# Attention on eight cores: every second group of values leaves PSUM through ScalarE instead of VectorE

## The chip, the cores and the metric

The kernel runs on all eight cores of one Trainium2 chip. Each core works on one quarter of the positions of one of the two batch entries and exchanges nothing with the others. The metric is device time in microseconds of the slowest core.

## What is computed

One encoder layer. Its middle part, which matters here, is attention with compressed keys and values:

```python
kv = (rms_norm(c_kv, kv_norm_g) @ w_ukv).reshape(B, S, N_HEADS, QK_NOPE + V_DIM)
k_nope, v = kv[..., :QK_NOPE], kv[..., QK_NOPE:]
k = rms_norm(jnp.concatenate([k_nope, k_pe], axis=-1), k_head_g)      # then RoPE on the last 64
def attend(q_blk):
    s = jnp.einsum('bqhd,bkhd->bhqk', q_blk, k).astype(jnp.float32) * scale
    p = jax.nn.softmax(s, axis=-1).astype(v.dtype)
    return jnp.einsum('bhqk,bkhd->bqhd', p, v)
```

B is 2, the sequence S is 8192, there are 8 heads with 128 plain and 64 rotary dimensions, and values have 128 dimensions. Before attention stand a norm and the input projection, beside it a gated branch, and behind it a merge with gates, an output projection, a norm and a gated MLP with a convolution of width 3.

## The kernel before, in words

Each core has 2048 queries and all 8192 keys of its batch entry. It goes through phases: the compressed keys (`kvnT`), the queries, a short piece for two neighbouring positions, attention, the gated branch, the merge, and the MLP. The order of the work is written out by hand for every engine, and semaphores tie the engines together.

**Blocks and steps.** Attention is a sequence of 16 blocks, two for each of the 8 heads h (`b = 2h` and `2h + 1`, 1024 queries each). A block has 64 steps, one for each 128 keys; n counts steps over all blocks, `kt = n % 64` those of a block. In a step TensorE makes the scores of 128 keys by 1024 queries in a pair of PSUM banks (`scores`, L710 to L715), ScalarE takes the exponential of the pair into one of six buffers `Pb` (L1177, a 128x1024 ACTIVATE), and TensorE multiplies it with the values (`values_1`, L730 and L731, and `values_2`, L739 and L740) into PSUM banks 4 and 5. VectorE adds the exponentials of two steps at a time to a running sum (`add_pair`, L1475, a 128x2048 addition in f32). All ACTIVATEs stand at L1008 in the profile and all such additions at L1269, since helpers issue them.

**Groups.** A head's keys and values are made from the compressed ones while the head before is being worked on, in 16 groups of 512 keys. `make_1` and `make_2` (L748 to L771) leave a group's keys in one bank and its values in the bank beside it. Then `k_out` on ScalarE copies the keys to `KT` (L1149) and `v_out` on VectorE copies the values to `VV` (L1463), both 128x512 from f32 in PSUM to bf16. `GEN_AT` names the steps at which groups are made. For head 0, groups 0 to 3 come before the first step and the others every 4 steps. For each later head, groups 0 to 7 stand at kt = 8, 14, 22, 28, 36, 42, 50 and 56 of the block `2h - 1`, and groups 8 to 15 at kt = 0, 6, 14, 20, 28, 34, 42 and 48 of the block `2h`. So an odd-numbered group comes three pairs of steps after the even one before it, and the next even one four pairs later. With i = 16h + g, i and g are odd together. Blocks with an odd number are called odd blocks below, and the last of them, block 15, makes nothing.

**The ring.** Three pairs of banks (`RING`) are handed out in turn to the scores of a step ("s"), a group ("g") or the sum over partitions ("b"). `slot_free` makes TensorE wait until the user three turns before is done with its pair: a step when its exponential is done (`p_exp`), a group when both copies are done (`k_ev` and `w_ev`), a sum when ScalarE has taken its logarithm (`p_ln`). For a group made at step n, the scores of step n + 5 take over its pair.

**At a block's start.** VectorE folds the running sum (`fold`), takes one half of the block's output out of PSUM (`take_b`, L1487), and begins a new sum with a copy (L1472). ScalarE takes the other half (`take_a`). The first `values_1` of the new block waits for both. At kt = 6 TensorE sums over partitions (`sums`, L775 and L776), ScalarE makes the inverse with a logarithm and an exponential (`inverse`), and VectorE scales the output (`normalise`) after the pair of kt = 12.

**Further waits.** An exponential waits until its `Pb` buffer is free, thus for the addition of three pairs before (`p_acc`) and for TensorE. An addition waits for the addition before it (`p_acc`) and for the exponentials of its two steps. On ScalarE `k_out` of a group made at step n stands behind the exponential of step n + 2; on VectorE `v_out` stands ahead of the addition of steps n and n + 1.

Of the kernel before, what the change touches and what calls it, by code (L numbers as in the profile page):

```python
# [11 lines left out]
AF = mybir.ActivationFunctionType  # L12
# [80 lines left out]
def build():  # L93
# [35 lines left out]
    PB = [psum[:, i * 512:(i + 1) * 512] for i in range(8)]  # L129
    mem = Mem(big, CAP)  # L130

    def sem(name):
        return es.enter_context(nc.semaphore(name))
# [72 lines left out]
    VV = mem.alloc(S, BF16, "B")  # L206
# [90 lines left out]
    k_mm, k_ev, w_mm, w_ev = [sem(n) for n in ("k_mm", "k_ev", "w_mm", "w_ev")]  # L297
# [58 lines left out]
    def ring(kind, i):  # L356

        b = RING[TURN[(kind, i)] % 3]
        return b, b + 1
# [36 lines left out]
    def unit(si, x):  # L396

        return 2 * si + x + 8 * (si // NPAIR)

    def dunit(di):  # L400

        return 2 * NPAIR * (di // 8 + 1) + di
# [98 lines left out]
    def pe_prog(e):  # L501
# [182 lines left out]
        def slot_free(kind, i):  # L684

            u = TURN[(kind, i)]
            if u >= 3:
                was, j = USER[u - 3]
                if was == "s":
                    e.wait_ge(p_exp, j + 1)  # L690
                elif was == "g":
                    e.wait_ge(k_ev, j + 1)
                    e.wait_ge(w_ev, j + 1)
                else:
                    e.wait_ge(p_ln, j + 1)

        def scores(n):
            b, kt = divmod(n, 64)
            h, qb = divmod(b, 2)
            q0 = qb * 1024  # L700
            qa, qc, qx = slice(q0, q0 + 512), slice(q0 + 512, q0 + 1024), slice(qb * 512, (qb + 1) * 512)
            ks = slice(kt * 128, (kt + 1) * 128)
            ba, bb = ring("s", n)
            sa, sb = PB[ba], PB[bb]
            slot_free("s", n)
            if qb == 0 and kt % 4 == 0:
                i = 16 * h + kt // 4
                e.wait_ge(k_ev, i + 1)
                e.wait_ge(d_kx[i % 2], 32 * (i // 2 + 1))
            e.matmul(sa, lhsT=RT[LO, ks], rhs=QR[LO, h, qx], start=True, stop=False, skip_group_check=True)  # L710
            e.matmul(sb, lhsT=RT[HI, ks], rhs=QR[HI, h, qx], start=True, stop=False, skip_group_check=True)  # L711
            e.matmul(sa, lhsT=KT[LO, ks], rhs=QN[LO, h, qa], start=False, stop=False, skip_group_check=True)  # L712
            e.matmul(sb, lhsT=KT[HI, ks], rhs=QN[HI, h, qc], start=False, stop=False, skip_group_check=True)  # L713
            e.matmul(sa, lhsT=KX[LO, ks], rhs=QX[LO, h, qx], start=False, stop=True, skip_group_check=True).then_inc(p_sa, 1)  # L714
            e.matmul(sb, lhsT=KX[HI, ks], rhs=QX[HI, h, qx], start=False, stop=True, skip_group_check=True).then_inc(p_s, 1)  # L715

        def values_1(n):
            b, kt = divmod(n, 64)
            ks = slice(kt * 128, (kt + 1) * 128)
            first = kt == 0  # L720
            e.wait_ge(p_exp, n + 1)
            if first and n > 0:
                e.wait_ge(p_oca, b)
                e.wait_ge(p_oc, b)
            if b % 2 == 0 and kt % 4 == 0:
                e.wait_ge(w_ev, 16 * (b // 2) + kt // 4 + 1)
            if n % 2 == 0 and not first:
                e.wait_ge(p_v2a, n)
                e.wait_ge(p_pv, n)
            e.matmul(PB[4], lhsT=VV[LO, ks], rhs=Pb[n % NP][LO, 0:512], start=first, stop=False, skip_group_check=True).then_inc(p_v1a, 1)  # L730
            e.matmul(PB[5], lhsT=VV[HI, ks], rhs=Pb[n % NP][HI, 512:1024], start=first, stop=False, skip_group_check=True).then_inc(p_v1b, 1)  # L731
# [10 lines left out]
        def make_1(h, g):  # L742
            gs = slice(g * 512, (g + 1) * 512)
            bk, bv = ring("g", 16 * h + g)
            slot_free("g", 16 * h + g)
            inst = None
            for c in range(2):
                inst = e.matmul(PB[bk], lhsT=wkv[LO, c, h * 128:(h + 1) * 128], rhs=kvnT[LO, c, gs], start=(c == 0), stop=False, skip_group_check=True)  # L748
                if c == 1:
                    inst.then_inc(k_h1, 1)  # L750
                for j in (0, 1) if c == 0 else (2, 3):
                    kk = slice(g * 512 + j * 128, g * 512 + (j + 1) * 128)
                    for cc in range(2):
                        inst = e.matmul(PB[bv][:, j * 128:(j + 1) * 128], lhsT=kvnT[HI, cc, kk], rhs=wkv[HI, cc, 1024 + h * 128:1152 + h * 128], start=(j == 0 and cc == 0), stop=False, skip_group_check=True)
            inst.then_inc(w_h1, 1)
# [28 lines left out]
        for n in range(0, N_ALL, 2):  # L784
            if n in GEN_AT:
                make_1(*GEN_AT[n])
            if n in SUM_AT:
                slot_free("b", SUM_AT[n])
                sums(SUM_AT[n], *ring("b", SUM_AT[n]))
            if n + 3 < N_ALL:  # L790
                scores(n + 3)
            if n in GEN_AT:
                make_2(*GEN_AT[n])
            if n > 0:
                values_1(n - 2)
                values_1(n - 1)
            if n + 4 < N_ALL:
                scores(n + 4)
            if n > 0:
                values_2(n - 2)  # L800
                values_2(n - 1)
        values_1(N_ALL - 2)
        values_1(N_ALL - 1)
        values_2(N_ALL - 2)
# [155 lines left out]
        for si, (hf, j) in enumerate(STEPS):  # L960
# [3 lines left out]
            for x, vg in enumerate((1, 0)):  # L964
                u = unit(si, x)
                b = PR[u % 3]
# [20 lines left out]
            if j == NPAIR - 1:  # L987
                for f in range(8):
                    di = hf * 8 + f
                    u = dunit(di)  # L990
                    b = PR[u % 3]
# [14 lines left out]
    def act_prog(e):  # L1006
        def act(out, in_, func, **kw):
            return e.activation(out=out, in_=in_, func=func, **kw)  # L1008
# [137 lines left out]
        def k_out(h, g):  # L1146
            i = 16 * h + g
            e.wait_ge(k_mm, i + 1)
            act(KT[:, g * 512:(g + 1) * 512], PB[ring("g", i)[0]], AF.Identity).then_inc(k_ev, 1)  # L1149

        def inverse(b, ba):
# [13 lines left out]
        for g in range(4):  # L1165
            k_out(0, g)
        for n in range(N_ALL):
            b, kt = divmod(n, 64)
            h = b // 2
            ba, bb = ring("s", n)  # L1170
            e.wait_ge(p_sa, n + 1)
            e.wait_ge(p_s, n + 1)
            if n >= NP:
                e.wait_ge(p_pv, n - NP + 1)
                e.wait_ge(p_v2a, n - NP + 1)
                e.wait_ge(p_acc, (n - NP) // 2 + 1)
            act(Pb[n % NP], psum[:, ba * 512:(ba + 2) * 512], AF.Exp, scale=rstdk[:, kt * 8 + h:kt * 8 + h + 1]).then_inc(p_exp, 1)  # L1177
            if n - 2 in GEN_AT:
                k_out(*GEN_AT[n - 2])
            if b > 0 and kt == 2:  # L1180
                take_a(b - 1)
            if n - 3 in SUM_AT:
                inverse(SUM_AT[n - 3], ring("b", SUM_AT[n - 3])[0])
# [17 lines left out]
        for j in range(4):  # L1201
            for c in range(4):
                v_gelu(j + 1, c)
            for f in range(8):
                i = 1 + j * 8 + f
# [38 lines left out]
        for si, (hf, j) in enumerate(STEPS):  # L1244
            for x, vg in enumerate((1, 0)):
                cc = j + 22 * vg
                b = PR[unit(si, x) % 3]
# [9 lines left out]
    def dve_prog(e):  # L1257
# [201 lines left out]

        def v_out(h, g):  # L1460
            i = 16 * h + g
            e.wait_ge(w_mm, i + 1)
            e.tensor_copy(out=VV[:, g * 512:(g + 1) * 512], in_=PB[ring("g", i)[1]]).then_inc(w_ev, 1)  # L1463

# [31 lines left out]
        for g in range(4):  # L1496
            v_out(0, g)
        for n in range(0, N_ALL, 2):
            b, kt = divmod(n, 64)
            if n in GEN_AT:  # L1500
                v_out(*GEN_AT[n])
            if kt == 0 and b > 0:
                fold(b - 1)
                take_b(b - 1)
            add_pair(n)
            if n - 6 in SUM_AT:
                normalise(SUM_AT[n - 6])
# [132 lines left out]
        for si, (hf, j) in enumerate(STEPS):  # L1640
            li, ri = (1, 0) if hf == 0 else (2, 3)
            for x, vg in enumerate((1, 0)):
                cc = j + 22 * vg
                b = PR[unit(si, x) % 3]
# [15 lines left out]
            if j == NPAIR - 1:  # L1660
                for f in range(8):
                    di = hf * 8 + f
                    b = PR[dunit(di) % 3]
# [286 lines left out]
```

## Time and profile before

| | us |
|---|---|
| median of three runs | 2729.65 |
| the three runs | 2729.65, 2948.64, 2729.03 |
| the profiled execution, span of the slowest core (core 0) | 2732.7 |
| the profiled execution, spans of all cores | 2716.2 to 2732.7 |
| attention on core 0, first scores to the last block's `take_b` | 478.3 to 1835.8 |

For the profiled execution only its spans are known; no separate time of it is given beside them. One of the three runs is some 8% above the other two, which agree within 0.7 us. In the profile each group of instructions is named by line, engine, operation and operands. `big` is all of on-chip memory and `psum` all of PSUM. Two matmuls that use separate halves of TensorE's rows run beside each other, so their busy times overlap. An engine's instruction can start before the last one's recorded end, so durations and start-to-start distances differ; both are used below, and it is said which.

### The profile page before, as it was taken

Reading aid. Unit: us, or ns where it says so; the run is one execution under the profiler, and the core shown is the slowest. Engines: PE = TensorE matmul, PEld = TensorE weight load, DVE = VectorE, ACT = ScalarE, POOL = GpSimd, SP = SyncE. Lnnn points to the kernel's source line nnn. Section 1 sums busy time; section 2 is a strip of 40 time slices with the busy share of each in tenths; the row PEclk is TensorE's granted clock in tenths of the full one; section 3 lists DMA queues with packets and bytes.
Section 4 is the critical chain, followed back from the end, with each engine's and each line's share of the span. In section 5 each row is a group of like instructions: output and inputs, shape, how many; then the busy total and the mean of one; then the engine's idle time right before and its main releaser. Section 6 shows DMA issues by size and latency. Waiting matters only on the chain.

```text
span 2732.7 us, 58634 instructions; the slowest of 8 cores (2716.2 to 2732.7 us)
## 1 busy us (share of the span) xinstructions
PE 2494.8 (91%) x19473; PEld 1266.0 (46%) x19562; DVE 2024.5 (74%) x1821; ACT 1668.7 (61%) x1810; POOL 487.4 (18%) x431
## 2 busy tenths in 40 slices
PE   3885776999999999999999999999999999999999
PEld 1332324545455454554545545444455554444444
DVE  3775675999999999999999999985512157744981
ACT  2663472988888888888888888883211124421440
POOL 4642162000000000000000000002433223431440
PEclk9997897999999999999999999999999999999999
DMA  9854201100000000000000000421074244774655
GB/s 144 126 114 131 67 8 44 28 10 17 12 15 17 9 17 11 16 17 11 16 11 16 17 12 15 83 50 37 5 119 43 25 98 55 94 108 85 88 69 114
DMA packets 154571, 134.76 MB, mean 49 GB/s; under 512 B 41904, under 2 KB 136496, under 8 KB 154032
## 3 DMA queue, kind: packets, MB, share of 16 engines
q0 software_dynamic: 100608, 66.89, 19.0%
q1 hardware_dynamic: 53680, 64.11, 8.5%
q8 instruction: 176, 2.88, 0.4%
q14 instruction: 107, 0.88, 0.1%
HBM read 159.58 MB, written 13.11 MB: 63 GB/s over the span
## 4 chain that ended last, share of the span: by engine, by line
PE 50%; DVE 33%; issue 10%; ACT 3%; DMA 2%; POOL 1%; DVEq 1%; SPq 0%; ACTq 0%; another core or an unknown queue 0%; POOLq 0%
PE psum L324 28%; DVE big L1269 25%; PE psum L998 5%; DVE big L1260 4%; ACT big L1008 3%; PE psum L710 3%; PE psum L730 2%; PE psum L712 2%; PE psum L714 2%; PE psum L739 2%; DVE big L1353 1%; DVE big L1463 1%; POOL big L1677 1%; DMA big<-posp 1%; PE psum L775 1%
## 5 line engine op out<-in xcount | busy, mean ns | idle before, releaser
L1008 ACT ACTIVATE big<-psum,big 128x1024 bf16<-128x1024 f32 (+3 forms) x1143 | 1214.7, 1107 | 332.3 <-PE psum L324 236.9
L1269 DVE TENSOR_TENSOR big<-big 128x2048 f32<-128x2048 bf16 (+3 forms) x558 | 1195.5, 2145 | 60.3 <-PE psum L324 10.5
L324 PE MATMUL psum<-big 128*128 128x512 bf16 (+4 forms) x5435 | 1022.6, 344 | 142.6 <-ACT big L1008 50.1
L324 PEld LDWEIGHTS psum<-big 128*128 128x128 bf16 x5510 | 484.4, 98 | 666.5 <-issue 213.0
L1008 ACT ACTIVATE big<-psum 128x1024 bf16<-128x1024 f32 (+7 forms) x454 | 317.9, 721 | 505.1 <-PE psum L324 397.0
L710 PE MATMUL psum<-big 64*128 64x512 bf16 x1024 | 387.1, 378 | 31.9 <-DVE big L1463 20.3
L711 PE MATMUL psum<-big 64*128 64x512 bf16 x1024 | 389.6, 380 | 0.0
L713 PE MATMUL psum<-big 64*128 64x512 bf16 x1024 | 387.3, 378 | 0.0
L715 PE MATMUL psum<-big 64*128 64x512 bf16 x1024 | 387.1, 378 | 0.0
L712 PE MATMUL psum<-big 64*128 64x512 bf16 x1024 | 386.7, 378 | 0.0
L714 PE MATMUL psum<-big 64*128 64x512 bf16 x1024 | 386.7, 378 | 0.0
L1260 DVE SCALAR_TENSOR_TENSOR big<-psum,big 128x1023 f32<-128x1023 f32 (+5 forms) x435 | 355.9, 842 | 39.3 <-ACT big L1008 11.6
L1269 DVE TENSOR_TENSOR big<-psum,big 128x410 f32<-128x410 f32 (+4 forms) x202 | 98.7, 528 | 357.8 <-ACT big L1008 179.2
L1677 POOL TENSOR_TENSOR big<-big 128x512 bf16<-128x512 f32 (+7 forms) x227 | 260.0, 1159 | 488.3 <-DVE big L1269 193.4
L730 PE MATMUL psum<-big 64*128 64x512 bf16 x1024 | 304.8, 378 | 25.9 <-DVE big L1487 25.3
L739 PE MATMUL psum<-big 64*128 64x512 bf16 x1024 | 305.8, 379 | 0.7 <-PE psum L731 0.7
L740 PE MATMUL psum<-big 64*128 64x512 bf16 x1024 | 305.8, 379 | 0.0
L731 PE MATMUL psum<-big 64*128 64x512 bf16 x1024 | 305.1, 378 | 0.0
L1683 POOL DMA_DIRECT2D big<-wC x8 | 4.2, 562 | 1299.0 <-PE psum L770 1299.0
L1008 ACT ACTIVATE big<-big 128x512 f32<-128x512 f32 (+6 forms) x182 | 146.2, 819 | 91.6 <-DVE big L1269 48.4
L710 PEld LDWEIGHTS psum<-big 64*128 64x128 bf16 x1024 | 96.1, 94 | 205.1 <-issue 141.2
L998 PE MATMUL psum<-big 128*128 128x512 bf16 x658 | 146.7, 379 | 2.0 <-POOL big L1834 1.3
(97 smaller groups left out, 2209.2 us busy)
## 6 DMA issues: line engine op xcount, KB each, us to landing
big<-wup POOLq DMA_DIRECT2D x44, 512.0 KB, 7.3
big<-big SPq DMA_DIRECT2D x320, 64.0 KB, 2.0
big<-xkv POOLq DMA_DIRECT2D x12, 1024.0 KB, 20.6
big<-wdn POOLq DMA_DIRECT2D x16, 704.0 KB, 8.0
big<-xq SPq DMA_DIRECT2D x5, 1640.0 KB, 17.8
big<-xkv SPq DMA_DIRECT2D x4, 2048.0 KB, 12.8
out<-big SPq DMA_DIRECT2D x32, 256.0 KB, 5.6
xn_keep<-big SPq DMA_DIRECT2D x4, 1024.0 KB, 11.3
```

What stands on the lines that cost most here:

```text
L324: inst = e.matmul(out, lhsT=l, rhs=rh, start=(i == 0), stop=(i == len(pairs) - 1))
L710: e.matmul(sa, lhsT=RT[LO, ks], rhs=QR[LO, h, qx], start=True, stop=False, skip_group_check=True)
L711: e.matmul(sb, lhsT=RT[HI, ks], rhs=QR[HI, h, qx], start=True, stop=False, skip_group_check=True)
L712: e.matmul(sa, lhsT=KT[LO, ks], rhs=QN[LO, h, qa], start=False, stop=False, skip_group_check=True)
L713: e.matmul(sb, lhsT=KT[HI, ks], rhs=QN[HI, h, qc], start=False, stop=False, skip_group_check=True)
L714: e.matmul(sa, lhsT=KX[LO, ks], rhs=QX[LO, h, qx], start=False, stop=True, skip_group_check=True).then_inc(p_sa, 1)
L715: e.matmul(sb, lhsT=KX[HI, ks], rhs=QX[HI, h, qx], start=False, stop=True, skip_group_check=True).then_inc(p_s, 1)
L730: e.matmul(PB[4], lhsT=VV[LO, ks], rhs=Pb[n % NP][LO, 0:512], start=first, stop=False, skip_group_check=True).then_inc(p_v1a, 1)
L739: e.matmul(PB[5], lhsT=VV[LO, ks], rhs=Pb[n % NP][LO, 512:1024], start=False, stop=end, skip_group_check=True).then_inc(p_v2a, 1)
L1008: return e.activation(out=out, in_=in_, func=func, **kw)
L1260: return e.scalar_tensor_tensor(out=out, in0=in0, scalar=scalar, in1=in1, op0=op0, op1=op1)
L1269: return e.tensor_tensor(out=out, in0=in0, in1=in1, op=op)
```

## The change

Of the groups of values those with an odd number are no longer copied by VectorE. ScalarE copies them as an Identity, directly in front of its copy of the same group's keys. There is no semaphore of their own for these: the increment of `k_ev` behind the key copy stands for both. `w_ev` now counts even groups only, and TensorE's waits follow, in `slot_free` and in `values_1`. Of the 128 copies of values 64 move.

```diff
@@ slot_free
                     e.wait_ge(k_ev, j + 1)
-                    e.wait_ge(w_ev, j + 1)
+                    if j % 2 == 0:
+                        e.wait_ge(w_ev, j // 2 + 1)
@@ values_1
             if b % 2 == 0 and kt % 4 == 0:
-                e.wait_ge(w_ev, 16 * (b // 2) + kt // 4 + 1)
+                i = 16 * (b // 2) + kt // 4
+                if i % 2 == 0:
+                    e.wait_ge(w_ev, i // 2 + 1)
+                else:
+                    e.wait_ge(k_ev, i + 1)
@@ k_out, on ScalarE
             e.wait_ge(k_mm, i + 1)
+            if i % 2 == 1:
+                e.wait_ge(w_mm, i + 1)
+                act(VV[:, g * 512:(g + 1) * 512], PB[ring("g", i)[1]], AF.Identity)
             act(KT[:, g * 512:(g + 1) * 512], PB[ring("g", i)[0]], AF.Identity).then_inc(k_ev, 1)
@@ v_out, on VectorE
             i = 16 * h + g
+            if i % 2 == 1:
+                return
             e.wait_ge(w_mm, i + 1)
             e.tensor_copy(out=VV[:, g * 512:(g + 1) * 512], in_=PB[ring("g", i)[1]]).then_inc(w_ev, 1)
```

How VectorE's order changes around the start of an odd block and in it. The 128x2048 additions are `add_pair`, the CAST of 128x512 is `v_out`, and COPY is `take_b`. Before:

```order
L1269 TENSOR_TENSOR big<-big 128x2048 x8
L1269 TENSOR_TENSOR big<-big 128x1024
L1487 COPY big<-psum 128x512
L1472 CAST big<-big 128x2048
L1269 TENSOR_TENSOR big<-big 128x2048 x3
L1463 CAST big<-psum 128x512
L1269 TENSOR_TENSOR big<-big 128x2048 x3
L1269 TENSOR_TENSOR big<-big 128x1024
L1463 CAST big<-psum 128x512
L1269 TENSOR_TENSOR big<-big 128x2048 x4
L1463 CAST big<-psum 128x512
L1269 TENSOR_TENSOR big<-big 128x2048 x3
```

The same place after the change, with the lines of the changed file:

```order
L1277 TENSOR_TENSOR big<-big 128x2048 x11
L1277 TENSOR_TENSOR big<-big 128x1024
L1497 COPY big<-psum 128x512
L1482 CAST big<-big 128x2048
L1277 TENSOR_TENSOR big<-big 128x2048 x3
L1473 CAST big<-psum 128x512
L1277 TENSOR_TENSOR big<-big 128x2048 x3
L1277 TENSOR_TENSOR big<-big 128x1024
L1277 TENSOR_TENSOR big<-big 128x2048 x4
L1473 CAST big<-psum 128x512
L1277 TENSOR_TENSOR big<-big 128x2048 x7
L1473 CAST big<-psum 128x512
```

Every second copy is gone, and 7 additions stand between two copies where 3 and 4 stood around one.

ScalarE's order at the start of an even block, before. The first row is the key copy of group 8 with `take_a` behind it, the lone 128x512 that of group 9, and the two other 128x1024 rows are the logarithm and the exponential of `inverse`:

```order
L1008 ACTIVATE big<-psum 128x512 x2
L1008 ACTIVATE big<-psum,big 128x1024 x6
L1008 ACTIVATE big<-psum 128x512
L1008 ACTIVATE big<-psum,big 128x1024
L1008 ACTIVATE big<-psum 128x1024
L1008 ACTIVATE big<-big 128x1024
L1008 ACTIVATE big<-psum,big 128x1024 x7
L1008 ACTIVATE big<-psum 128x512
```

And after the change:

```order
L1013 ACTIVATE big<-psum 128x512 x2
L1013 ACTIVATE big<-psum,big 128x1024 x6
L1013 ACTIVATE big<-psum 128x512 x2
L1013 ACTIVATE big<-psum,big 128x1024
L1013 ACTIVATE big<-psum 128x1024
L1013 ACTIVATE big<-big 128x1024
L1013 ACTIVATE big<-psum,big 128x1024 x7
L1013 ACTIVATE big<-psum 128x512
```

The copy of group 9 has become two, ahead of one exponential and of the logarithm that frees the sum's pair of banks.

## Rows read from the trace of the kernel before

**Rows 1.** The page: busy time by engine; the exponentials' group (busy, mean ns, idle before)

```profile
PE 2494.8 (91%) x19473; PEld 1266.0 (46%) x19562; DVE 2024.5 (74%) x1821; ACT 1668.7 (61%) x1810; POOL 487.4 (18%) x431
...
L1008 ACT ACTIVATE big<-psum,big 128x1024 bf16<-128x1024 f32 (+3 forms) x1143 | 1214.7, 1107 | 332.3 <-PE psum L324 236.9
```

The columns of the next table are the stretch and its length, then the busy time of PE, PEld, DVE, ACT and POOL with their instructions, the granted clock of TensorE, the DMA share and GB/s.

**Rows 2.** Table by stretch, one `take_b` to the next: blocks 1, 2, 3, 13

```profile
565.00:651.40 86.40, 82.50 (x824) 44.12 (x824) 79.83 (x45) 74.34 (x76) 0.00 (x0) 0.98 0.06 15
651.40:735.20 83.80, 79.25 (x784) 41.85 (x784) 78.82 (x43) 74.96 (x76) 0.00 (x0) 1.00 0.05 14
735.20:822.10 86.90, 82.74 (x824) 44.17 (x824) 79.85 (x46) 74.14 (x76) 0.00 (x0) 0.98 0.06 15
...
1587.40:1672.20 84.80, 81.06 (x824) 43.66 (x824) 79.79 (x45) 73.89 (x76) 0.00 (x0) 1.00 0.06 15
```

**Rows 3.** Waits between 540 and 1790 us: who waited for whom, us, times, longest

```profile
ACT big L1008 <- PE psum L770: 56.3, 104, 2.6
DVE big L1463 <- PE psum L767: 41.1, 14, 4.3
...
ACT big L1008 <- DVE big L1269: 23.8, 79, 1.9
PE psum L710 <- DVE big L1463: 20.3, 57, 0.6
```

**Rows 4.** VectorE in order of time in block 1, and late in block 2

```profile
605.14 9.47 DVE L1269 TENSOR_TENSOR big<-big 128x2048 f32<-128x2048 bf16 x4
614.53 0.68 DVE L1463 CAST big<-psum 128x512 bf16<-128x512 f32 x1
615.13 7.08 DVE L1269 TENSOR_TENSOR big<-big 128x2048 f32<-128x2048 bf16 x3
622.12 0.69 DVE L1463 CAST big<-psum 128x512 bf16<-128x512 f32 x1
...
714.84 19.06 DVE L1269 TENSOR_TENSOR big<-big 128x2048 f32<-128x2048 bf16 x8
```

**Rows 5.** TensorE behind an odd-numbered group in block 3

```profile
757.09 0.38 PE L739 MATMUL psum<-big 64*128 64x512 bf16 x1
...
758.09 0.37 PE L710 MATMUL psum<-big 64*128 64x512 bf16 x1 [0.60 <-DVE big L1463]
...
760.24 0.38 PE L710 MATMUL psum<-big 64*128 64x512 bf16 x1
```

**Rows 6.** ScalarE at the same group

```profile
756.09 0.60 ACT L1008 ACTIVATE big<-psum 128x512 bf16<-128x512 f32 x1 [0.52 <-PE psum L770]
756.58 2.11 ACT L1008 ACTIVATE big<-psum,big 128x1024 bf16<-128x1024 f32 x2
```

**Rows 7.** Groups of head 0 in block 0: VectorE, then ScalarE

```profile
492.11 0.68 DVE L1463 CAST big<-psum 128x512 bf16<-128x512 f32 x1
...
497.30 0.68 DVE L1463 CAST big<-psum 128x512 bf16<-128x512 f32 x1
...
492.12 0.60 ACT L1008 ACTIVATE big<-psum 128x512 bf16<-128x512 f32 x1 [0.52 <-PE psum L770]
```

**Rows 8.** Start of block 2: VectorE, then ScalarE, then TensorE

```profile
659.88 0.69 DVE L1463 CAST big<-psum 128x512 bf16<-128x512 f32 x1 [1.83 <-PE psum L767]
...
665.74 5.82 DVE L1269 TENSOR_TENSOR big<-big 128x2048 f32<-128x2048 bf16 x3 [0.58 <-ACT big L1008]
...
659.90 0.60 ACT L1008 ACTIVATE big<-psum 128x512 bf16<-128x512 f32 x1 [2.57 <-PE psum L770]
...
661.39 1.02 ACT L1008 ACTIVATE big<-psum 128x1024 f32<-128x1024 f32 x1
...
662.56 0.37 PE L710 MATMUL psum<-big 64*128 64x512 bf16 x1 [0.56 <-ACT big L1008]
```

**Rows 9.** TensorE at the start of block 3

```profile
736.04 0.37 PE L730 MATMUL psum<-big 64*128 64x512 bf16 x1 [2.36 <-DVE big L1487]
...
736.59 0.63 PE L710 MATMUL psum<-big 64*128 64x512 bf16 x1
```

## The prediction

> **What bounds the kernel now.** I read the busy shares first, then the table by stretch, then the waits of attention, and last the engines in order of time. The page gives TensorE 91%, VectorE 74% and ScalarE 61% of the span [rows 1], which would say that VectorE does not matter. But the change touches attention alone, and there the table by stretch shows something else: of an even block's 83.80 us VectorE is busy 78.82, TensorE 79.25 and ScalarE 74.96 [rows 2]. Three engines lie within 5 us, so the waits must tell. Between 540 and 1790 us ScalarE waits 79 times for VectorE's addition and TensorE 57 times for VectorE's copy of values, 20.3 us in all. VectorE waits at that copy only 14 times, once a block, up to 4.3 us [rows 3]. So outside a short stretch at each block's start VectorE works without a gap, and the two others wait for it.
>
> In order of time that is plain. VectorE goes from copy to copy in 614.53 - 605.14 + 0.60 (the copy's own start to the next addition's, 615.13 - 614.53) = 9.99 us with four additions and 622.12 - 614.53 = 7.59 us with three: 17.58 us for seven pairs of steps and two copies, with no wait [rows 4]. Late in a block, where no groups are made, eight additions take 19.06 us in all, and three take 7.08, so five more take 11.98: additions start 2.396 apart.
>
> **What one copy costs VectorE.** Seven pairs without copies would be 7 x 2.396 = 16.77 us. So the two copies cost 17.58 - 16.77 = 0.81, 0.405 each, and not their 0.68 in the profile. The rows say why. Four additions starting at 605.14 have their last start at 605.14 + 3 x 2.396 = 612.33. The copy starts at 614.53, 2.20 later, and so 0.09 before the addition's recorded end at 614.61, and the next addition starts 0.60 after the copy. An addition directly behind an addition waits for its semaphore and starts 2.396 later. With the copy between them they lie 2.80 apart, 0.405 more.
>
> The Trainium skill has a rule that speaks for another size: VectorE: DVE Perf Modes, section "The DRAIN you can't avoid", says that a VectorE instruction does not start before the one ahead has left the pipeline, and that a semaphore between them costs nothing extra. By that rule a removed copy would give back all of its 0.68. The trace does not agree for this pair, since the copy starts 0.09 before the addition ends [rows 4]; the larger size is the second rival below.
>
> **What TensorE and ScalarE need for the same seven pairs.** One pair of steps takes TensorE 760.24 - 758.09 = 2.15 us without a wait [rows 5]. In head 0 two pairs and a group take 497.30 - 492.11 = 5.19 [rows 7], so a group is 5.19 - 4.30 = 0.89. Seven pairs and two groups are 15.05 + 1.78 = 16.83 us. On ScalarE two exponentials take 2.11 to the end of the second, and one lasts 1.107 [rows 1], so they start 1.00 apart where nothing holds them; the key copy keeps the next one off for 756.58 - 756.09 = 0.49 [rows 6]. Fourteen exponentials and two copies are 14.98. The change adds one copy of the same form and source, 0.49: 15.5. VectorE falls to 17.58 - 0.405 = 17.17. It stays the longest of the three, 0.34 above TensorE and 1.7 above ScalarE.
>
> **An odd group inside a block.** The price of the change would be a pair of banks that is held longer. Before, at a group in block 3, ScalarE starts the key copy at 756.09 after waiting for TensorE, VectorE ends the value copy at 757.94, and TensorE goes on at 758.09, having been ready since 757.09 + 0.22 = 757.31 [rows 5, 6] (0.22 is the distance of two such matmuls, 2.15 / 10). With the change ScalarE starts the values at 756.09, the keys at 756.58 and is done at 757.18; with the same 0.15 from copy to TensorE that is 757.33. So the pair is free just when TensorE wants it, and the wait of 0.60 to 0.78 at this group goes away. The next exponential starts 0.49 later, at 757.07, but VectorE needs it only two additions on. Hence the edit's gain inside a block is VectorE's 0.405 at each odd group. The bounds: nothing, if TensorE cannot follow; 0.68, if all of the copy's time comes back.
>
> Blocks 1, 3, ... 13 have four such groups (1, 3, 5, 7) and blocks 2, 4, ... 14 three (11, 13, 15): 7 x 4 + 7 x 3 = 49 groups, 49 x 0.405 = 19.8 us.
>
> **Group 9, at the start of an even block.** Here VectorE is not the bound. It waits 1.83 us for the group, later 0.58 for an exponential, and TensorE waits for ScalarE's logarithm [rows 8]. The chain runs through ScalarE: key copy at 659.90, one exponential, the logarithm from 661.39, then TensorE's scores at 662.56, then the exponential that VectorE's addition of 665.74 waits for. The second copy in front pushes all of it by 0.49. VectorE saves its copy and its 1.83 of waiting, but stands again at that addition, some 0.45 to 0.49 later than before. I take +0.45; as bounds, 0 (if slack on the chain takes it up) and +0.60 (the copy's whole duration). Seven blocks: +3.2 us. What is late next is nothing else: from 665.74 VectorE has no gap again.
>
> **Head 0.** Eight odd groups. In the loop the period of 5.19 is TensorE's as much as VectorE's (2 x 2.396 + 0.405 = 5.20), so a faster VectorE gains nothing; ScalarE waits 0.52 there at each group [rows 7], which takes in the added 0.49. Before the loop two added copies push the first exponential by some 0.2. I take 0, between -0.2 per group of the six in the loop (-1.2) and +1.
>
> **Other work moved.** The transfers of keys to their second layout wait for `k_ev`, 0.49 later at odd groups, and are used twelve steps later at the soonest: nothing. No DMA and no other queue is passed.
>
> **Sum.** -19.8 + 3.2 + 0 = -16.6 us, against the profiled span of 2732.7: 2716.1. The span lies 3.05 us above the median of the runs, and the saving is the same for both: 2729.65 - 16.6 = 2713. That is -0.6%; a measurement of this kernel can tell about 2% from no change.
>
> **Rivals.**
> - *TensorE takes over.* Its margin is 0.34 us in 17.17, and it still waits at even groups. For: in block 3 there are places at which the exponentials, and once the addition, come late behind TensorE. Against: it has waits now that the change removes. If half of the gain stays, -9.9 + 3.2 = -7 us: 2723.
> - *A copy is worth its full 0.68.* -33.3 + 3.2 = -30 us: 2699.5. For: the busy time falls by that. Against: the start-to-start distances [rows 4], and TensorE's 16.83 would just equal 17.58 - 0.68 = 16.90.
> - *Clock.* At the start of block 3 TensorE waits 2.36 us and then shows matmuls of 0.63 in place of 0.38 [rows 9], the lower of its two levels, 1.2 in place of 2.4 GHz. Block 13 shows a granted clock of 1.00 and lasts 84.80, blocks 1 and 3 show 0.98 and last 86.40 and 86.90 [rows 2]: such a fall costs 1.6 to 2.1 us. If the moved copies brought one into each of the 7 even blocks, which now show 1.00, it would be +7 x 1.7 = +12, so -5 us: 2725. The Trainium skill (TensorE: Matmul & The Clock Gate, section "A second HAM failure mode: psum-queue depth-cycling") says that short idle times while matmuls cycle through PSUM banks can do this. The trace does not bear it out for the waits of 0.6 and less in even blocks.
> - *The other side: ScalarE holds the ring.* If ScalarE reaches the odd group one exponential late, its two copies end 1.00 later than worked out above, and TensorE waits longer than it does now. Then ScalarE, not VectorE, releases the pair, and its added 0.49 lies on the path of all 62 odd groups in the loop: +30 us, 2760. It decides from the point at which ScalarE no longer waits for TensorE at `k_out`. Against: it does so 104 times now, for 56.3 us [rows 3], and has 1.7 us of room in seven pairs.
> - *The change does not do what it says:* excluded by the order, which shows the copies moved.
>
> **How the numbers follow.** Forecast 0.55, with its own range 2706 to 2720 (0.3 to 0.5 per copy, both ends for group 9, and two clock falls at odd blocks more or fewer). TensorE takes over 0.2, full copy 0.08, clock 0.07, ScalarE 0.1. The range from 2700 to 2731 leaves out the last and the far edge of the second. Faster by over 2% (below 2675) no case gives: 0.01; slower by over 2% (above 2784) would need the last rival and more: 0.02; within 2%: 0.97.
>
> **What would show it.** In the changed profile: 64 copies at VectorE's line; seven additions and one copy from copy to copy in about 17.2 us; odd blocks about 1.6 shorter and even blocks about 0.8 shorter, at the same clock; TensorE's waits for VectorE's copy about halved and hardly any for ScalarE at odd groups; VectorE's wait at the first value copy gone in even blocks, with a longer one for the exponential behind it. Wrong would be a VectorE with gaps in the middle of blocks (TensorE or ScalarE took over), 16.9 or less per seven pairs (full copy), or waits of TensorE for ScalarE behind odd groups (the ring).

## The result, and the profile after

The changed kernel takes 2714.93 us (median of four runs, 2714.01 to 2718.86), the kernel before 2729.25 (median of three, 2729.03 to 2729.65). The medians lie 14.3 us apart. The ratio is 0.9951, with a 95% interval of 0.9937 to 0.9964, which makes 13 us: clear of noise and far under 2%. The forecast was 2713. In some runs of most versions, of the kernel before too, at least four cores show a lower granted clock and the time is longer, so times and ratios here are of the other runs, and of the four experiments made on a chip where every run was like that (e5, e6, e7 and e9) only blocks on the other four cores are read, and no times.

The page's first part after. VectorE has 64 instructions less than before [rows 1] and is 35 us less busy, ScalarE has 64 more:

```profile
PE 2491.9 (92%) x19562; PEld 1262.0 (46%) x19562; DVE 1989.4 (73%) x1757; ACT 1676.3 (62%) x1874; POOL 487.4 (18%) x431
```

Table by stretch after, core 5, blocks 1, 2 and 3, columns as for [rows 2]. A clock fall means that TensorE's granted clock drops to its lower level for a while, so that the block's mean lies under 1.00:

```profile
566.60:649.60 83.00, 80.81 (x824) 43.58 (x824) 77.68 (x41) 74.49 (x81) 0.00 (x0) 1.00 0.06 15
649.60:733.10 83.50, 79.19 (x784) 41.62 (x784) 76.65 (x39) 75.82 (x81) 0.00 (x0) 1.00 0.05 14
733.10:817.80 84.70, 82.49 (x824) 44.18 (x824) 77.70 (x41) 73.96 (x80) 0.00 (x0) 0.98 0.06 15
```

Against [rows 2] an odd block without a fall is 1.8 us shorter (83.00 for 84.80), one with a fall 1.7 or 2.2 (84.70), and this even block 0.3. In order of time VectorE on core 1 in block 2, and then from the first group of block 3, is what was forecast. It goes from copy to copy in 701.95 - 684.77 = 17.18 us with seven additions and no wait, where [rows 4] gave 17.58 with two copies:

```profile
684.77 0.68 DVE L1473 CAST big<-psum 128x512 bf16<-128x512 f32 x1
685.38 16.66 DVE L1277 TENSOR_TENSOR big<-big 128x2048 f32<-128x2048 bf16 x7
701.95 0.68 DVE L1473 CAST big<-psum 128x512 bf16<-128x512 f32 x1
...
742.69 17.60 DVE L1277 TENSOR_TENSOR big<-big 128x2048 f32<-128x2048 bf16 x8
```

The waits between 535 and 1780 us, core 5. TensorE waited 57 times and 20.3 us for VectorE's copy before [rows 3]; now 8 times, 2.5 us, far less than the half that was forecast. Its waits for ScalarE lie, but for one of 0.16 us, 10 to 12 us into the even blocks, where group 9 and the logarithm are. VectorE waits for a copy's group 8 times instead of 14, but 19 times for ScalarE, 30.0 us:

```profile
DVE big L1277 <- ACT big L1013: 30.0, 19, 1.9
DVE big L1473 <- PE psum L772: 25.6, 8, 4.3
...
PE psum L711 <- ACT big L1013: 13.1, 18, 1.0
...
PE psum L711 <- DVE big L1473: 2.5, 8, 0.4
```

Since every block's length can be read on every core, the gain splits up. Means over the eight cores of the profiled executions, in us. A fall is counted where an odd block is more than 1.2 longer than the shortest one of its kernel. In all versions these are exactly the blocks whose mean granted clock is under 0.995; no even block from 2 to 12 is:

| | before | after | difference, all such blocks |
|---|---|---|---|
| first scores to first `take_b` (block 0) | 86.7 | 89.1 | +2.3 |
| odd blocks 1 to 13 without a fall (shortest) | 84.8 | 83.0 | 7 x -1.8 = -12.7 |
| odd blocks with a fall, of 56 | 45 | 26 | -4.2 (rest of the odd blocks' mean, 86.26 to 83.85) |
| even blocks 2 to 12 | 83.78 | 83.27 | 6 x -0.51 = -3.1 |
| blocks 14 and 15 | 83.78, 80.49 | 83.99, 80.07 | -0.2 |
| attention | 1357.5 | 1339.7 | -17.8 |
| ahead of the first scores, and behind attention | 470.0, 896.0 | 472.3, 897.2 | +3.5 |
| span | 2723.6 | 2709.2 | -14.3 |

The rows of attention add up to -17.9, as the block lengths are rounded.

The stretch ahead of attention holds nothing that was changed but four groups of head 0. Its mean varies between 467 and 475 over the profiled executions below, too much to tell what two copies there cost.

### The profile page after: what moved, and what is told of

Its sections match the earlier page's. It is cut to its first block, busy times and chain, and to the rows that moved or that the text cites. A ratio compares the mean times of both kernels' runs of the same rounds, so it can differ in the third digit from the quotient of the medians.

```text
span 2717.2 us, 58659 instructions; the slowest of 8 cores (2699.9 to 2717.2 us)
## 1 busy us (share of the span) xinstructions
PE 2491.9 (92%) x19562; PEld 1262.0 (46%) x19562; DVE 1989.4 (73%) x1757; ACT 1676.3 (62%) x1874; POOL 487.4 (18%) x431
## 4 chain that ended last, share of the span: by engine, by line
PE 59%; DVE 25%; issue 8%; ACT 4%; DMA 2%; POOL 1%; SPq 1%; DVEq 0%; ACTq 0%; POOLq 0%
PE psum L324 29%; DVE big L1277 18%; PE psum L1003 5%; PE psum L711 4%; DVE big L1268 4%; PE psum L735 4%; PE psum L715 4%; PE psum L713 4%; ACT big L1013 4%; PE psum L744 4%; DVE big L1361 1%; PE psum L759 1%; PE psum L772 1%; POOL big L1687 1%; DMA big<-posp 1%
## 5 line engine op out<-in xcount | busy, mean ns | idle before, releaser
L1013 ACT ACTIVATE big<-psum,big 128x1024 bf16<-128x1024 f32 (+3 forms) x1143 | 1191.8, 1121 | 295.4 <-PE psum L324 234.2
L1013 ACT ACTIVATE big<-psum 128x512 bf16<-128x512 f32 (+6 forms) x518 | 349.4, 705 | 514.1 <-PE psum L324 398.0
```

## The experiments

All versions but e10 and e12 are made from one generalised form of the change, with a rule for which groups VectorE keeps:

```diff
+    def on_dve(i):
+        h, g = divmod(i, 16)
+        return ...            # the rule, below
+    def n_dve(i):
+        return sum(on_dve(j) for j in range(i + 1))
@@ slot_free, values_1, k_out and v_out
-        if i % 2 == 0: e.wait_ge(w_ev, i // 2 + 1)
+        if on_dve(i): e.wait_ge(w_ev, n_dve(i))
```

**Block 0 (e1_head0_back).** The one stretch that got slower was forecast at 0. In the changed kernel ScalarE on core 5 in block 0, then VectorE from one even group to the next:

```profile
491.79 1.08 ACT L1013 ACTIVATE big<-psum 128x512 bf16<-128x512 f32 x2 [0.57 <-PE psum L775]
492.76 4.13 ACT L1013 ACTIVATE big<-psum,big 128x1024 bf16<-128x1024 f32 x4
497.41 0.60 ACT L1013 ACTIVATE big<-psum 128x512 bf16<-128x512 f32 x1 [0.52 <-PE psum L775]
...
497.39 0.69 DVE L1473 CAST big<-psum 128x512 bf16<-128x512 f32 x1 [0.80 <-PE psum L772]
...
508.26 0.69 DVE L1473 CAST big<-psum 128x512 bf16<-128x512 f32 x1 [0.80 <-PE psum L772]
```

Two groups take 508.26 - 497.39 = 10.87 us, where [rows 7] give 2 x 5.19 = 10.38. ScalarE's wait of 0.52 is still there behind the added copy, and has not taken it in. TensorE, same place, first scores and then the scores that follow the next group's `make_1`:

```profile
494.10 0.38 PE L711 MATMUL psum<-big 64*128 64x512 bf16 x1
...
495.39 0.38 PE L753 MATMUL psum<-big 64*128 64x512 bf16 x1
...
496.03 0.37 PE L711 MATMUL psum<-big 64*128 64x512 bf16 x1 [0.23 <-ACT big L1013]
```

From 495.39 to 496.03 are 0.64 in place of 0.22. These scores take over the pair of banks of the step five after the odd group, whose exponential stands behind both copies. The version:

```diff
+        return g % 2 == 0 or h == 0
```

> Head 0's odd groups are copied by VectorE again; the odd groups of heads 1 to 7 stay on ScalarE. Theory: in block 0 the added ScalarE copy delays the exponentials that free the ring for TensorE, 0.5 us per odd group, so block 0 (first scores to first take_b) falls from 88.6 back to 86.7 us and two groups again take 10.4 us instead of 10.9; blocks 1 to 15 stay as in the changed kernel; in all -1.9 us against it. Rival (block 0 is longer because of the copies before the loop, or for another reason): the period inside block 0 stays at 10.9.

Block 0 took 86.7 us on all eight cores, as before the change, and the shortest odd blocks 83.0. So the 2.3 us come from the odd groups of head 0. The time, 2716.94 (ratio 0.9947, interval 0.9928 to 0.9967), cannot show 2 us.

**Group 9 (e2_g9_back, e7_g9_only).** The second cost of the prediction, by itself, in both directions. VectorE and ScalarE of the changed kernel at the start of block 2, core 1, where [rows 8] show a wait for the group and then one for the exponential:

```profile
657.78 2.29 DVE L1277 TENSOR_TENSOR big<-big 128x2048 f32<-128x2048 bf16 x1 [1.87 <-ACT big L1013]
661.86 5.82 DVE L1277 TENSOR_TENSOR big<-big 128x2048 f32<-128x2048 bf16 x3 [1.78 <-ACT big L1013]
...
655.52 1.09 ACT L1013 ACTIVATE big<-psum 128x512 bf16<-128x512 f32 x2 [2.59 <-PE psum L775]
...
657.49 1.04 ACT L1013 ACTIVATE big<-psum 128x1024 f32<-128x1024 f32 x1
```

The logarithm starts 1.97 behind the first copy, not 1.49, and the addition at 661.86 comes 6.34 behind it, not 665.74 - 659.90 = 5.84: 0.50 later.

```diff
e2_g9_back
+        return g % 2 == 0 or g == 9
e7_g9_only
+        return g != 9 or h == 0
```

> Group 9 of every head is copied by VectorE again, all other odd groups stay on ScalarE. Theory: the logarithm of the sum is released 0.49 us earlier and with it the scores and the exponential that VectorE waits for, so blocks 2, 4, ... 14 fall from 83.2 to about 82.75 us, 3 us over seven blocks; VectorE waits about 1.8 us at group 9's copy again. Rival (TensorE has become the bound in even blocks, as the wait of 0.46 us of VectorE for ScalarE in their middle suggests): the gain is swallowed there and the blocks stay at 83.1 or more.

> The kernel before with only group 9 of heads 1 to 7 moved to ScalarE. Theory: nothing is gained at that place, since VectorE waits there, and the logarithm comes 0.49 us later: even blocks go from 83.8 to 84.25 us, odd blocks stay as before, +3 us in all. Rival (VectorE gains its 0.4 there too): 83.8 or less.

With group 9 back, even blocks 2 to 12 took 82.62 us on average, 0.65 under the changed kernel. With group 9 alone moved, even blocks took 84.3 in some and 84.7 in others where 83.8 stood, +0.5 or +0.9 and 0.7 on average, on four cores. Both say the same: moving this group costs 0.65 to 0.7 us, and gives VectorE nothing. The rival, that TensorE swallows the gain, falls. For e2 there is no ratio, only two times, 2713.03 and 2715.66.

**Both back (e3_both_back).**

```diff
+        return g % 2 == 0 or g == 9 or h == 0
```

> Both of the two edits before: head 0 and group 9 stay on VectorE, 49 groups are moved. Theory: the two gains add up, block 0 at 86.7 and even blocks at 82.75 us, about 2710 us where the changed kernel has 2715. Rival: as for the two alone.

Block 0 took 86.7 and even blocks 2 to 12 82.59 us: the two add up, to 2.3 + 6 x 0.68 = 6.4 us on the mean of the cores. But attention came to 1339.3, only 0.4 under the changed kernel's 1339.7, and the time to 2717.73, not 2710 (ratio 0.9950, 0.9933 to 0.9967). The 6 us went to the clock: 53 of 56 odd blocks had a fall, not 26, and 27 more falls by 1.7 us on eight cores are 5.7 us. The shortest odd blocks still took 83.0.

**Leaving the copies out (e5_dropped).** Odd groups of heads 1 to 7 copied by neither engine. Removed from `k_out`:

```diff
-                act(VV[:, g * 512:(g + 1) * 512], PB[ring("g", i)[1]], AF.Identity)
```

> The odd groups of values of heads 1 to 7 are copied by nobody: this leaves out that part of the computation, and their place keeps head 0's values. It gives VectorE's saving without ScalarE's cost. Theory (ScalarE's added copies lie in its waits, except at group 9): odd blocks take the same 83.0 us (84.7 with a clock fall) as with the copies on ScalarE, even blocks 82.6 as with group 9 on VectorE, seven pairs 17.17 us in both. Rival (the added copies cost something everywhere): odd blocks come down by a further 0.3 us or more.

One odd block of 28 had no fall and took 83.0; those with a fall took 84.6 to 85.0, even blocks 82.6, with two at 82.9 or more on each core. These are the lengths of e2 and e3. So on ScalarE the other copies inside a block cost nothing that block lengths show.

**Twice the copy (e6_twice).** e3, with a second copy at each moved group:

```diff
+                act(spare, PB[ring("g", i)[1]], AF.Identity)
                 act(VV[:, g * 512:(g + 1) * 512], PB[ring("g", i)[1]], AF.Identity)
```

> The version with head 0 and group 9 on VectorE (49 groups moved), but ScalarE makes each moved copy twice, once into a spare buffer: the pair of banks is held 0.49 us longer, and ScalarE needs 14 x 1.00 + 4 x 0.49 = 15.96 us for seven pairs. Theory (the moved copy just fits before TensorE comes back): TensorE now waits some 0.5 us behind each odd group, needs 16.83 + 0.5 = 17.33, and passes VectorE's 17.17 by a little: odd blocks at 83.2 to 84.5 us without a clock fall, not 83.0. Rival (ScalarE has room and the ring does not matter): 83.0 and 82.6 as before. Rival (the hold lies on the path in full): 83.0 + 4 x 0.49 = 85.0 and 82.6 + 1.5 = 84.1.

TensorE behind an odd group, core 4:

```profile
773.38 0.38 PE L752 MATMUL psum<-big 64*128 64x512 bf16 x1
...
774.15 0.37 PE L719 MATMUL psum<-big 64*128 64x512 bf16 x1 [0.38 <-ACT big L1021]
```

It comes 774.15 - 773.38 = 0.77 behind. In the changed kernel, core 1, block 2, the same place shows 0.28, so the loss is 0.49, the length of the second copy:

```profile
675.60 0.38 PE L744 MATMUL psum<-big 64*128 64x512 bf16 x1
...
675.88 0.37 PE L711 MATMUL psum<-big 64*128 64x512 bf16 x1
```

Odd blocks without a fall came to 83.7 to 84.2 and even ones mostly to 83.5 us: 0.7 to 1.2 over four groups and 0.9 over three. So the hold of the ring does count, once it lasts longer than TensorE stays away, and of 0.49 more some 0.2 to 0.3 arrive. This is the mechanism of the slower rival; with one copy it is just not reached.

**All groups moved (e4_all_moved).**

```diff
+        return False
```

> All 128 groups of values are copied by ScalarE, in front of the keys. VectorE then needs 7 x 2.396 = 16.77 us for seven pairs, TensorE 16.83 and ScalarE 14 x 1.00 + 4 x 0.49 = 15.96. Theory: TensorE is the bound, seven pairs take 16.85 to 17.1 us instead of 17.17, so little is gained inside blocks (at most 0.3 per even group), and block 0 pays 0.5 us for each of six more groups: 2712 to 2720 us. Rival (ScalarE holds the ring everywhere): every even group costs another 0.49, seven pairs take 17.7 or more, and the kernel lands at 2740 or above.

VectorE on core 3 in block 1:

```profile
602.91 9.48 DVE L1284 TENSOR_TENSOR big<-big 128x2048 f32<-128x2048 bf16 x4 [0.27 <-ACT big L1020]
612.61 7.08 DVE L1284 TENSOR_TENSOR big<-big 128x2048 f32<-128x2048 bf16 x3 [0.21 <-ACT big L1020]
620.29 9.48 DVE L1284 TENSOR_TENSOR big<-big 128x2048 f32<-128x2048 bf16 x4 [0.60 <-ACT big L1020]
```

VectorE now has gaps in the middle of a block, and seven pairs take 620.29 - 602.91 = 17.38 us: more than the changed kernel's 17.18, where 16.85 to 17.1 was expected, and less than the ring rival's 17.7. Block 0 took 91.7, again 2.6 for six more groups, and even blocks 2 to 12 83.82. What kept the time at 2718.71 (ratio 0.9954, 0.9924 to 0.9983) was, by the blocks, the clock again: no odd block had a fall, and all lay between 82.7 and 83.1. TensorE waited for VectorE's take 15 times, at most 1.8 us on core 1, where the kernel before and the changed one show up to 2.4.

**The take ahead of the fold (e9, e10, e11).** So a wait of TensorE at the blocks' starts, and what the clock does behind it, moves as much time as the change. It can be shortened without touching the copies:

```diff
@@ VectorE, at a block's start
-                fold(b - 1)
                 take_b(b - 1)
+                fold(b - 1)
```

> The version with head 0 and group 9 on VectorE, and besides VectorE takes its half of the output out of PSUM before it folds the running sum, at each block's start. TensorE waits for that take, 2.36 us at odd blocks and 1.01 at even ones. Theory: the fold's 1.14 us leave TensorE's wait, which becomes 1.2 and about 0; the clock does not fall behind 1.2 us, as it did not behind 1.01, so odd blocks show no 84.7 but 83.0 or up to 1.1 less, even blocks 81.5 to 82.6; 12 us or more below the version with both back, 2690 to 2703 us. Rival (the falls come from something else at the blocks' starts): some odd blocks keep 1.7 us more than others and the gain is under 8 us.

> The kernel before with VectorE's take in front of its fold, and all copies of values on VectorE. Theory: the two edits are independent, the falls of the clock go, odd blocks take 84.8 - 0.7 = 84.1 us and even ones 83.8 - 0.7 = 83.1, attention about 1336 us instead of 1357.5, and the kernel about 2708 us. Rival (the falls go only where copies have left VectorE): odd blocks still show 85.8 or more in most cases.

> The version with take before fold, head 0 and group 9 on VectorE and 49 groups moved, once more, for a time on an undisturbed chip. By its blocks (82.3 and 81.9 us, block 0 85.4) attention is 1316 us, 41 below the kernel before: 2686 to 2692 us.

TensorE at the start of block 3 in e10, which is the kernel before with this edit alone, core 1:

```profile
719.14 0.37 PE L730 MATMUL psum<-big 64*128 64x512 bf16 x1 [0.97 <-DVE big L1487]
719.15 0.39 PE L731 MATMUL psum<-big 64*128 64x512 bf16 x1
719.36 0.37 PE L730 MATMUL psum<-big 64*128 64x512 bf16 x1
719.37 0.38 PE L731 MATMUL psum<-big 64*128 64x512 bf16 x1
719.57 0.37 PE L710 MATMUL psum<-big 64*128 64x512 bf16 x1
```

It waits 0.97 where [rows 9] have 2.36, and its matmuls stay at 0.37 where there they went to 0.63. In e9, e10 and e11 no odd block had a fall, of 28, 56 and 56. Odd blocks took 83.8 to 84.1 in e10 and 82.3 to 82.7 in e9 and e11; even ones 83.1 and, but for block 14, 81.9. e10 takes 2706.44 us, ratio 0.9911 (0.9888 to 0.9934), as expected. e11, with 49 groups moved besides, takes 2692.80 (2692.48 to 2699.21), ratio 0.9866 (0.9844 to 0.9887): the fastest version, below both kernels. It lies 0.8 above its own forecast of 2686 to 2692. That stood on the mean core's attention of 1316 us. In the profiled execution the mean was 1317.5, and the slowest core had 1320.3 with a block 14 of 86.2. The rival for e10 falls. With the falls out of the way, moving the 49 copies is worth 1334.2 - 1317.5 = 16.7 us of attention.

**The changed kernel again (e12_change_again).**

> The changed kernel itself once more, for the number of clock falls. If their number (26 of 56 odd blocks on all cores, 45 before) belongs to the kernel's own rhythm, it is within 8 of 26 again and the kernel takes 2713 to 2717 us; if it was chance, it is nearer to 45 and the kernel is up to 4 us slower. Blocks without a fall last 83.0 and 83.1 to 83.5 us either way.

29 of 56 odd blocks had a fall, within the 8 expected, so the smaller number came again. But for block 14 the blocks without a fall came out as in the first profile, to 0.1 us. The median was 2717.95 against 2729.16 for the kernel before on that chip, ratio 0.9955 (0.9939 to 0.997): the time is 1 us above the range expected for it, the ratio agrees with the first.

## Why the prediction was right, and which of its steps were not

- *VectorE bounds the inside of a block, and a copy costs it 0.405, not 0.68.* Shown: 17.18 us for seven pairs where 17.17 was forecast. The odd blocks without a fall gained 1.81, not 4 x 0.405 = 1.62. The rest has a reason in the rows: at group 1 the copy stands behind `normalise`, and the addition after it does not directly follow an addition even without the copy, so there the copy is worth its 0.60 to the next start. In block 3 the stretch from behind group 0's copy to group 2's copy was 767.24 - 749.12 = 18.12 us on core 0 before and is 760.21 - 742.69 = 17.52 on core 1 after, the eight operations of 17.60 us above being seven additions and `normalise` with nothing between:

```profile
749.12 8.21 DVE L1269 TENSOR_TENSOR big<-big 128x2048 f32<-128x2048 bf16 x4
...
767.24 0.68 DVE L1463 CAST big<-psum 128x512 bf16<-128x512 f32 x1
...
760.21 0.69 DVE L1473 CAST big<-psum 128x512 bf16<-128x512 f32 x1
```

  3 x 0.405 + 0.60 = 1.82. The larger rival, 0.68 for each, is refuted, and with it the use made here of the Trainium skill's rule (VectorE: DVE Perf Modes, "The DRAIN you can't avoid"), by which it would have been the size. The same section of the Trainium skill lets an instruction that is not held start earlier, and the trace shows that for this copy, which starts 0.09 before the addition's end [rows 4].
- *Inside a block ScalarE's copy is free and TensorE keeps a margin.* Right, for heads 1 to 7. Shown by e5 (no gain from leaving it out) and, from the other side, by e6 and e4. The forecast that the pair of banks is free just when TensorE comes back was close: 0.28 in place of 0.22.
- *Group 9 costs 0.45 per even block.* Right in mechanism, but the size was off: 0.50 in the rows, 0.65 by e2 and 0.7 by e7, above the bound of 0.60. What makes up the difference between the rows and the blocks is not shown. Even blocks gained 0.51, not 3 x 0.405 - 0.45 = 0.77; with group 9 back they gain 83.78 - 82.62 = 1.16, close to 3 x 0.405.
- *Head 0 at nothing.* This step failed. The prediction let ScalarE's wait of 0.52 take in the added 0.49. But that wait comes after four exponentials, and TensorE needs the third of them for the ring before it: the term was +2.3 us, outside its bound of +1.
- *Other work moved, at nothing.* This step failed in block 14. There TensorE's scores wait for the transfer that brings the last group's keys, group 15's, to their second layout. That transfer starts when the key copy is done. At the same point GpSimd begins to issue the loads of the next phase's weights (`wC`, 512 KB each). Core 5 before, core 5 after, and TensorE after:

```profile
1720.72 3.71 POOL L1683 DMA_DIRECT2D big<-wC  x7 [1298.51 <-PE psum L770]
1720.93 0.46 SPq L474 DMA_DIRECT2D big<-big  x1
...
1716.78 4.23 POOL L1693 DMA_DIRECT2D big<-wC  x8 [1283.46 <-PE psum L775]
1717.53 0.46 SPq L474 DMA_DIRECT2D big<-big  x1
...
1727.95 0.58 PE L711 MATMUL psum<-big 64*128 64x512 bf16 x1 [2.66 <-DMA big<-big]
```

  The transfer goes out 0.21 us behind the first load before and 0.75 behind it after, and the median of its two parts lands 6.5 us after its issue before and 9.2 after. TensorE waited 0 to 0.99 us for it before, and 0.92 to 2.98 after. Up to 1.9 the block stays at 83.2, but on cores 1, 3 and 5, with 2.3 to 3.0, it takes 85.0 to 85.7. These are the three slowest cores. The distance is 0.21 in every version in which ScalarE does not copy group 15's values (the kernel before, e5, e7, e10) and 0.75 or more in all others, and the mean wait is 0.4 to 0.6 us there and 1.6 to 2.4 here. No run was made to test it, and why some cores' transfers take longer is open.
- *Clock falls.* The prediction priced one at 1.6 to 2.1 us and had a rival in which more of them come in even blocks. No even block from 2 to 12 had one. The opposite came, in odd blocks: 45 became 26, worth -4.2 us, which no term held; -2.4 falls per core where the forecast's own range allowed for two. Five of the 19 fewer are those of block 1, whose wait for VectorE's take went from 2.30 to 1.94 us. With 1.94 (the changed kernel twice, e2) block 1 had no fall on any of 24 cores, with 2.30 (the kernel before, e1, e3) on 5 of 8 each time. So moving head 0's copies also gave something back. At the other odd blocks the wait stayed at 2.36.
- *Sum.* Attention lost 17.8 us on the mean core for a forecast 16.6. The misses were +2.3 in block 0, +2.5 in the seven even blocks (0.8 of it by block 14), -1.3 in odd blocks, -0.4 in block 15 and -4.2 by the clock. That they nearly cancel is luck, and so the total is better than its parts. The rest of the kernel was 3.5 us longer, for which no run shows a cause.

Open: why the falls follow the wait of 2.36 us in some blocks and not in others, and so why e3 has 53 of them. That they end with shorter waits is shown by e9 to e11; in e4 the wait is also shorter, which was only seen.

## What to carry to other kernels

Price a moved instruction by start-to-start distances in the row of its engine, with and without it; an instruction between two that wait for each other costs less than it lasts. Before letting an idle time of the receiving engine take in an added operation, look where in its order that idle time lies: a consumer that needs something between the addition and the idle time pays in full. Follow the semaphore of a delayed copy into the DMA queues too, up to the last group, where other loads may start beside it. And when the engines are balanced, count the clock falls in every block of every core before explaining a few microseconds, since a gain elsewhere can come back as falls, as the 6 us of e3 did.

## What was not expected of the hardware

A fall of the granted clock behind the same wait of 2.36 us is not certain. Falls came in 45 of 56 odd blocks before, in 26 and 29 in two executions of the changed kernel, in 37 in e1, 45 in e2 and 53 in e3, and in none of e4, e9, e10 and e11, whose waits are 1.8 us or less. Taking the odd blocks 1 to 13 of all cores that are read here by the wait of TensorE at their start, none of 240 had a fall behind 1.94 us or less, 2 of 4 behind 2.10 (block 5 in e6), 23 of 36 behind 2.30 and 264 of 336 behind 2.36. Mostly the same blocks have it on several cores. A block with one is 1.7 us longer, at 84.7 for 83.0.
